# Encoder block on eight cores: output projection, second norm and MLP with features on partitions

### What is the reference?

```python
mod = jax.nn.silu(c) @ w_ada + b_ada
shift1, scale1, gate1, shift2, scale2, gate2 = split(mod, 6)
h = rmsnorm(x, norm1_w) * (1.0 + scale1) + shift1
q, k, v, u, g_a, g_b = split(h @ w_in + b_in)
y_na = neighbourhood_attention(rmsnorm(q), rmsnorm(k), v, rpb) @ w_na_out
y_fn = fourier_mix(u) @ w_fn_out + b_fn_out
merged = sigmoid(g_a) * y_na + sigmoid(g_b) * y_fn
x = x + gate1 * (merged @ w_o)
h2 = rmsnorm(x, norm2_w) * (1.0 + scale2) + shift2
x = x + gate2 * (square(relu(h2 @ w_mlp_in)) @ w_mlp_out)
```

### Which lines change?

The output projection, the second norm and the MLP's down-projection now take the weights as the stationary operand and 512 tokens as the moving one, so that all of them have features on partitions. The inputs gain a transposed copy of the core's own x, and the output is stored transposed. The sum over features of the second norm is a product of the squares with a matrix of ones, which leaves the sum on every partition; VectorE normalizes a block of 512 tokens, and GpSimd applies scale and shift. The gates become one value per partition and are applied in VectorE's residual addition, so `Wo` and the quarters of `w2` are loaded by casting transfers and not scaled. The modulation is computed with the weights stationary and a single moving column. The merge runs token block by token block.

```diff
@@ tensor_program: modulation at the start, and in attention (bank 7, wada2) in the same form
-            e.wait_ge(s_screp, 1)
+            e.wait_ge(s_silu, 1)
             for nb in range(4):
...
-                for kc in range(8):
-                    ins = e.matmul(bank(nb % 2), lhsT=screp[:, kc, :], rhs=wada_buf[nb % 3][:, kc, :],
-                                   start=(kc == 0), stop=(kc == 7))
+                for oc in range(4):
+                    for kc in range(8):
+                        ins = e.matmul(bank(0)[:, nb * 4 + oc:nb * 4 + oc + 1],
+                                       lhsT=wada_buf[nb % 3][:, kc, oc * 128:(oc + 1) * 128], rhs=scb[:, kc:kc + 1],
+                                       start=(kc == 0), stop=(kc == 7))
                 ins.then_inc(s_ada_mm, 1)
@@ tensor_program: merge, output projection, MLP
             for it in range(32):
-                oc, tb = it // 4, it % 4
+                tb, oc = it // 8, it % 8
...
-            e.wait_ge(s_mT, 32)
-            e.wait_ge(s_Wo, 8)
+            e.wait_ge(d_Wo, 16)
+            def norm2_sum(tb):
+                e.wait_ge(s_sqx2, 2 * (tb + 1))
+                if tb >= 2:
+                    e.wait_ge(s_ln2, tb - 1)
+                for kc in range(8):
+                    ins = e.matmul(bank(6 + tb % 2), lhsT=ones, rhs=sqx2[tb % 2][:, kc, :], start=(kc == 0),
+                                   stop=(kc == 7))
+                ins.then_inc(s_ss2, 1)
+            for n in range(32):
+                tb, oc = n // 8, n % 8
+                if oc == 0:
+                    e.wait_ge(s_mT, 8 * (tb + 1))
+                if n >= 6:
+                    e.wait_ge(s_acc, n - 5)
+                for kc in range(8):
+                    ins = e.matmul(bank(n % 6), lhsT=Wo[:, kc, oc * 128:(oc + 1) * 128],
+                                   rhs=mT[:, kc, tb * 512:(tb + 1) * 512], start=(kc == 0), stop=(kc == 7))
                 ins.then_inc(s_wo, 1)
-                if g >= 2:
-                    h2_transpose(g - 2)
+                if tb >= 1 and oc == 4:
+                    norm2_sum(tb - 1)
...
                 for fc in range(8):
                     f = i * 8 + fc
-                    if f >= 2:
-                        e.wait_ge(s_aT, f - 1)
+                    if f >= 4:
+                        e.wait_ge(s_aT, f - 3)
...
+            e.wait_ge(s_acc, 32)
             up(0)
+            norm2_sum(3)
+            e.wait_ge(s_ln2, 4)
             for i in range(16):
                 if i + 1 < 16:
                     up(i + 1)
...
+                for oc in range(8):
+                    n = i * 8 + oc
+                    if n >= 4:
+                        e.wait_ge(s_out, n - 3)
+                    for fc in range(8):
+                        ins = e.matmul(bank(4 + n % 4), lhsT=W2q[qt % 2][:, fc, oc * 128:(oc + 1) * 128],
+                                       rhs=aTq[i % 2][:, fc, :], start=(fc == 0), stop=(fc == 7))
                     ins.then_inc(s_down, 1)
@@ scalar_program
+            for tb in range(4):
+                if tb >= 2:
+                    e.wait_ge(s_ss2, tb - 1)
+                for hf in range(2):
+                    e.wait_ge(s_acc, 8 * tb + 4 * hf + 4)
+                    e.activation(out=sqx2[tb % 2][:, 4 * hf:4 * hf + 4, :], in_=acc[tb][:, 4 * hf:4 * hf + 4, :],
+                                 func=AF.Square).then_inc(s_sqx2, 1)
+                e.wait_ge(s_ss2, tb + 1)
+                if tb >= 2:
+                    e.wait_ge(s_xn2, tb - 1)
+                e.activation(out=rstd2[tb % 2], in_=bank(6 + tb % 2), func=AF.Ln, scale=1.0,
+                             bias=eps1k).then_inc(s_ln2, 1)
+                e.wait_ge(s_ln2, tb + 1)
+                e.activation(out=rstd2[tb % 2], in_=rstd2[tb % 2], func=AF.Exp, scale=-0.5).then_inc(s_rstd2, 1)
+                if tb == 2:
+                    square(0, 8)
+            square(8, 128)
@@ vector_program: start of the modulation; the diagonal sums in attention go likewise
+            e.wait_ge(s_ada_mm, 4)
+            e.tensor_tensor(out=ppx[:, 0:16], in0=bank(0)[:, 0:16], in1=bada_pp[:, 0:16], op=ALU.add).then_inc(s_mod1, 1)
@@ vector_program: second norm and MLP
+            def normalize(tb):
+                e.wait_ge(s_rstd2, tb + 1)
+                if tb >= 1:
+                    e.wait_ge(s_h2T, 8 * tb)
+                e.tensor_tensor(out=xn2, in0=acc[tb], in1=bc(rstd2[tb % 2].unsqueeze(1), [128, 8, 512]),
+                                op=ALU.mult).then_inc(s_xn2, 1)
+            for n in range(32):
+                tb, oc = n // 8, n % 8
+                e.wait_ge(s_wo, n + 1)
+                e.wait_ge(d_xr[tb], 128)
+                e.scalar_tensor_tensor(out=acc[tb][:, oc, :], in0=bank(n % 6), scalar=gate1[:, oc:oc + 1],
+                                       in1=acc[tb][:, oc, :], op0=ALU.mult, op1=ALU.add).then_inc(s_acc, 1)
+                if tb >= 1 and oc == 7:
+                    normalize(tb - 1)
...
             activate(0)
+            normalize(3)
             for i in range(16):
...
+                    e.scalar_tensor_tensor(out=acc[tb][:, oc, :], in0=bank(4 + n % 4), scalar=gate2[:, oc:oc + 1],
+                                           in1=acc[tb][:, oc, :], op0=ALU.mult, op1=ALU.add).then_inc(s_out, 1)
@@ gpsimd_program
             e.dma_start(out=Wfn, in_=wfn_d.rearrange("(a p) n -> p a n", p=128)).then_inc(d_Wfn, 16)
+            e.dma_start(out=Wo, in_=wo_v).then_inc(d_Wo, 16)
...
+            def modulate(tb):
+                e.wait_ge(s_xn2, tb + 1)
+                for kc in range(8):
+                    e.tensor_scalar(out=h2T[:, kc, tb * 512:(tb + 1) * 512], in0=xn2[:, kc, :],
+                                    scalar1=gs2[:, kc:kc + 1], scalar2=sh2[:, kc:kc + 1], op0=ALU.mult,
+                                    op1=ALU.add).then_inc(s_h2T, 1)
+            e.wait_ge(s_gmm, 32)
             load_w1(0)
+            load_w2(0)
+            e.wait_ge(s_mod2, 6)
+            for tb in range(4):
+                modulate(tb)
@@ sync_program
             e.wait_ge(s_f2, 32)
+            for tb in range(4):
+                if tb == 1:
+                    e.wait_ge(s_gmm, 32)
+                if tb == 3:
+                    e.wait_ge(s_t1, 32)
+                    e.wait_ge(s_t2, 32)
+                for oc in range(8):
+                    e.dma_start(out=acc[tb][:, oc, :], in_=xT_v[:, oc, tb * 512:(tb + 1) * 512]).then_inc(d_xr[tb], 16)
```

More of the change, by code:

```diff
@@ L101, in build_program @@
         bada_pp = V(sm + 576, [128, 48], F32)
-        gate1_bc = V(4 * KB, [128, 1024], F32)
-        gate2_bc = V(8 * KB, [128, 1024], F32)
+        gate1 = V(sm + 768, [128, 8], F32)
+        gate2 = V(sm + 800, [128, 8], F32)
+        scb = V(sm + 832, [128, 8], BF16)
+        ones = V(4 * KB, [128, 128], BF16)
         stat = V(12 * KB, [128, 256], F32)
@@ L163, in build_program @@
         sbg = [V(143 * KB, [128, 512], F32), V(145 * KB, [128, 512], F32)]
-        t1 = [V(147 * KB, [128, 512], F32), V(149 * KB, [128, 512], F32)]
-        t2 = [V(151 * KB, [128, 512], F32), V(153 * KB, [128, 512], F32)]
-        stgo = [V(155 * KB, [128, 1024], F32), V(159 * KB, [128, 1024], F32)]
+        t1 = [V(94 * KB, [128, 512], F32), V(96 * KB, [128, 512], F32)]
+        t2 = [V(8 * KB, [128, 512], F32), V(10 * KB, [128, 512], F32)]
         Wo = V(179 * KB, [128, 8, 1024], BF16)
-        xr = [V(163 * KB, [128, 1024], F32), V(167 * KB, [128, 1024], F32)]
-        acc = V(99 * KB, [128, 16, 1024], F32)
+        acc = [V((147, 99, 115, 131)[i] * KB, [128, 8, 512], F32) for i in range(4)]
         W1q = [V(46 * KB, [128, 8, 1024], BF16), V(62 * KB, [128, 8, 1024], BF16)]
         W2q = [V(78 * KB, [128, 8, 1024], BF16), V(163 * KB, [128, 8, 1024], BF16)]
-        stg2 = [V(195 * KB, [128, 1024], F32), V(199 * KB, [128, 1024], F32)]
         h2T = V(14 * KB, [128, 8, 2048], BF16)
-        xs2 = [V(62 * KB + i * 2 * KB, [128, 1024], BF16) for i in range(3)]
-        junk2 = V(68 * KB, [128, 1024], BF16)
-        tmpT2 = V(70 * KB, [128, 8, 128], F32)
+        sqx2 = [V(62 * KB, [128, 8, 512], BF16), V(70 * KB, [128, 8, 512], BF16)]
+        xn2 = V(163 * KB, [128, 8, 512], F32)
+        rstd2 = [V(195 * KB + i * 2 * KB, [128, 512], F32) for i in range(2)]
         aTq = [V(179 * KB, [128, 8, 512], BF16), V(187 * KB, [128, 8, 512], BF16)]
@@ L183, in build_program @@
         wo_v = wo_d.rearrange("(kc p) n -> p kc n", p=128)
+        xT_v = xT_d.rearrange("(oc p) n -> p oc n", p=128)
+        out_v = out_d.rearrange("(oc p) n -> p oc n", p=128)
         w1_v = w1_d.rearrange("(kc p) n -> p kc n", p=128)
@@ L203, in build_program @@
         d_Wfn = sem("d_Wfn")
-        d_stgo = [sem(f"d_stgo{i}") for i in range(2)]
-        d_xr = [sem(f"d_xr{i}") for i in range(2)]
+        d_Wo = sem("d_Wo")
+        d_xr = [sem(f"d_xr{i}") for i in range(4)]
         d_w1 = [sem(f"d_w1_{i}") for i in range(4)]
```

(160 more changed lines are left out.)

110 lines of the change are left out of this document (15 added, 95 removed).

### What does the profiler show before the change?

How to read it: one execution, slowest core, us unless ns; L and a number is a source line. 1 busy time by engine, 2 the same in 40 slices (tenths; PEclk the granted TensorE clock), 3 DMA queues, 4 the chain that set the end, 5 groups by cost and what they waited for, 6 DMA issues and landing times.

```text
span 1400.3 us, 17166 instructions; the slowest of 8 cores (1391.9 to 1400.3 us)
## 1 busy us (share of the span) xinstructions
PE 1099.4 (79%) x5860; PEld 529.1 (38%) x5860; DVE 648.3 (46%) x792; ACT 444.3 (32%) x723; POOL 179.6 (13%) x150
## 2 busy tenths in 40 slices
PE   1255656575780778787499998969999999999998
PEld 0022322232440545455144443434444444444443
DVE  0257666767560556657122222893333333333333
ACT  0245454545103544444122222652111111211120
POOL 2000000000010000001033333226012211400000
PEclk9577867686995565656799999989999999999999
DMA  9911212120149442435700003747031221200112
GB/s 142 188 64 46 75 45 76 43 78 31 25 109 224 72 59 33 61 44 90 139 30 31 30 1 87 215 150 163 18 60 49 72 35 32 84 1 1 60 61 121
DMA packets 44948, 103.20 MB, mean 74 GB/s; under 512 B 5312, under 2 KB 22080, under 8 KB 44224
## 3 DMA queue, kind: packets, MB, share of 16 engines
q0 software_dynamic: 22176, 36.57, 17.6%
q1 hardware_dynamic: 22688, 65.54, 14.4%
HBM read 125.04 MB, written 12.58 MB: 98 GB/s over the span
## 4 chain that ended last, share of the span: by engine, by line
PE 64%; DMA 10%; issue 10%; DVE 9%; ACT 6%; DVEq 0%; POOL 0%; SPq 0%; ACTq 0%; POOLq 0%
PE ps_all L572 16%; PE ps_all L590 16%; PE ps_all L391 4%; PE ps_all L518 4%; PE ps_all L521 4%; PE ps_all L426 4%; DMA arena<-x 4%; DMA arena<-btab 3%; PE ps_all L450 2%; PE ps_all L401 2%; PE ps_all L387 2%; PE ps_all L527 2%; PE ps_all L524 2%; PE ps_all L463 2%; DVE arena L803 2%
## 5 line engine op out<-in xcount | busy, mean ns | idle before, releaser
L572 PE MATMUL ps_all<-arena 128*128 128x512 bf16 x1024 | 231.7, 380 | 4.0 <-DVE arena L931 2.6
L590 PE MATMUL ps_all<-arena 128*128 128x512 bf16 x1024 | 223.5, 379 | 0.0
L725 ACT ACTIVATE arena<-ps_all 128x512 f32<-128x512 f32 x128 | 76.4, 597 | 352.4 <-PE ps_all L572 351.6
L955 DVE SCALAR_TENSOR_TENSOR arena<-ps_all,arena 128x512 bf16<-128x512 f32 x128 | 88.5, 691 | 145.5 <-ACT arena L725 145.5
L572 PEld LDWEIGHTS ps_all<-arena 128*128 128x128 bf16 x1024 | 94.5, 97 | 138.7 <-issue 41.1
L590 PEld LDWEIGHTS ps_all<-arena 128*128 128x128 bf16 x1024 | 100.2, 98 | 120.8
L968 DVE TENSOR_TENSOR arena<-ps_all,arena 128x1024 f32<-128x1024 f32 x64 | 78.4, 1224 | 140.0 <-PE ps_all L590 140.0
L654 ACT ACTIVATE arena<-ps_all 128x640 bf16<-128x640 f32 x128 | 89.4, 704 | 87.2 <-PE ps_all L426 76.9
L426 PE MATMUL ps_all<-arena 64*128 64x128 bf16 x640 | 82.7, 285 | 43.5 <-ACT arena L654 41.8
L818 DVE SCALAR_TENSOR_TENSOR arena<-arena 128x512 bf16<-128x512 f32 (+1 forms) x36 | 81.0, 2293 | 55.9 <-ACT arena L640 55.9
L833 DVE TENSOR_TENSOR arena<-arena 128x640 bf16<-128x640 bf16 x128 | 63.8, 511 | 91.1 <-ACT arena L654 89.2
(11 more groups left out here) (111 smaller groups left out, 1239.7 us busy)
## 6 DMA issues: line engine op xcount, KB each, us to landing
arena<-x SPq DMA_DIRECT2D x50, 512.0 KB, 3.6
arena<-w SPq DMA_DIRECT2D x32, 512.0 KB, 4.0
arena<-w_ada POOLq DMA_DIRECT2D x12, 1024.0 KB, 10.6
arena<-w_in POOLq DMA_DIRECT2D x16, 512.0 KB, 20.5
arena<-w POOLq DMA_DIRECT2D x32, 256.0 KB, 9.9
out<-arena SPq DMA_DIRECT2D x16, 512.0 KB, 2.7
fscr<-arena SPq DMA_DIRECT2D x64, 64.0 KB, 2.0
arena<-fscr SPq DMA_DIRECT2D x4, 1024.0 KB, 19.9
```

What stands on the lines that cost most here:

```text
L572: ins = e.matmul(bank(f % 2), lhsT=W1q[qt % 2][:, kc, fc * 128:(fc + 1) * 128], rhs=h2T[:, kc, tb * 512:(tb + 1) * 512], start=(kc == 0), ...
L590: ins = e.matmul(PS[2 + n % 2][:, half * 512:(half + 1) * 512], lhsT=aTq[i % 2][:, fc, tl * 128:(tl + 1) * 128], rhs=W2q[qt % 2][:, fc, ha ...
L955: e.scalar_tensor_tensor(out=aTq[i % 2][:, fc, :], in0=bank(f % 2), scalar=0.0, in1=sqf[f % 2], op0=ALU.is_gt, op1=ALU.mult).then_inc(s_aT, 1)
```

### What were the times without the change?

| what | value |
|---|---|
| median of 3 runs (1402.45 to 1424.79) | 1405.63 us |
| the profiled execution | 1401.82 us |
| its span on the slowest core | 1400.3 us |
| TensorE busy in the span | 1099.4 us, 79% |
| VectorE, ScalarE, GpSimd busy | 648.3, 444.3, 179.6 us |

### Did it help?

The kernel now needs 1.8% less time.

The kernel after the change takes 1378.11 us (median of 4 runs, 1377.57 to 1379.95), against 1403.04 us for the kernel before in the same comparison: a ratio of 0.982, with a 95% interval of 0.9801 to 0.9839. It is 25 us, or 1.8%, faster. Some executions of any kernel run longer at a lower clock on some cores; the medians leave these out (one of the four before, 1424.79 us), and because some of cores 4 to 7 show this in most of the experiments (their MLP took 3 to 27 us longer), stages there are read from cores 0 to 3.

A forecast was written before the change was run, and what follows sets the result against it. Between gated merge and MLP, TensorE was taken to be held by other engines. Net 7 us there, 3 at the start, 3 in attention and 3 from banks, less 2 at w_fn: 14 us off 1405.6, so 1391 us, range 1372 to 1408.

The forecast's parts named there:

- the class: Whole kernel: chances 0.21 faster by over 2%, 0.69 within 2%, 0.10 slower.
- the MLP's four banks: In the MLP: four banks for each half were to gain 3 us.
- The output projection with its earlier start: Between merge and MLP: 60.4 us of products, starting about 1.5 us earlier, reach the MLP some 17 us sooner.
- the start: Between the last modulation product and first x load: evictions and diagonal sums nearly go, gaining 3 us.
- the wait for weights: At the w_fn load, for which TensorE waits 20.1 us: a larger x load beside it loses 2 us.
- The slow case: Narrow products at 0.2 us (24 us in attention), gate weights 6 us later, second norm held 10 us: about 1428 us.
- the late gate weights: Part of the slower ending: the gate weights come 6 us later.
- perhaps 3 us: In attention: modulation loses its VectorE sums but turns 64 products of 599 ns into 256 narrow ones, gaining perhaps 3 us.
- its fear of 0.2 us for each: In attention: each narrow product might take 0.2 us at the lower clock, 24 us in all.
- the late norm: After the MLP's first up-projection: TensorE waits about 8 us for the last block's squares (4.2 us), eight products and a logarithm.
- The 2 us: Inside the MLP: two normalizations of about 6.6 us each hold VectorE while it should empty banks, losing 2 us.

### Why was the prediction right or wrong?

**The sum.** Predicted were 1391 us (1372 to 1408) and most likely a change within 2%; measured were 1378.1 us and a ratio of 0.982. The direction and the class were right. The sum of terms was not: 14 us were forecast and 25 came. By the medians of the stages, attention gave 17.8 us and not 3, and the MLP's four banks gave 10.8 and not 3. The output projection with its earlier start gave 13.7 us (11.8, and 1.9 from a shorter merge) and not 17, the start lost 1.4 and did not gain 3, and the wait for weights lost 6.3 and not 2. That these errors ran both ways and partly cancelled is luck, and it helped to keep the time inside the range. The slow case asked for 0.2 us for each narrow product, gate weights 6 us later and a second norm held for 10 us; its parts, 40 us, make about 1431 us on top of 1391, not 1428. Of the three only the late gate weights came.

**The main cause: narrow modulation products in attention.** The prediction gave attention "perhaps 3 us", since 64 products of 512 columns became 256 of one column. This is the step that failed. Attention became 17.8 us shorter (238.8 to 221.0 us, medians of eight cores). With the narrow products alone put into the old kernel it took 225.8 us and the kernel 0.9895 of its time; with only the wide products put back into the new kernel it took 235.3 us, and the kernel's gain over the old one was 0.4% (on another chip) and not 1.8%. Eight times, eight wide products stood in TensorE's queue for about 3.4 us ahead of the scores that the softmax waits for; 32 narrow ones take 1.0 us there. The first such group in the old kernel, on core 3: the wide products, the next scores, and the exponential on ScalarE that waited for them (start us, us, engine, line; in square brackets the engine's idle time just before and what ended it):

```profile
469.90 3.46 PE L463 MATMUL ps_all<-arena 128*128 128x512 bf16 x8
...
473.29 0.45 PE L426 MATMUL ps_all<-arena 64*128 64x128 bf16 x5
...
473.89 0.70 ACT L654 ACTIVATE arena<-ps_all 128x640 bf16<-128x640 f32 x1 [3.33 <-PE ps_all L426]
```

The first group in the new kernel, on core 1:

```profile
473.16 0.99 PEld L447 LDWEIGHTS ps_all<-arena 128*128 128x128 bf16 x32
473.17 0.70 ACT L631 ACTIVATE arena<-ps_all 128x640 bf16<-128x640 f32 x1 [0.33 <-PE ps_all L413]
473.22 1.02 PE L447 MATMUL ps_all<-arena 128*128 128x1 bf16 x32
474.04 0.49 DVE L791 TENSOR_TENSOR arena<-arena 128x640 bf16<-128x640 bf16 x1 [0.54 <-ACT arena L631]
474.17 0.45 PEld L413 LDWEIGHTS ps_all<-arena 64*128 64x128 bf16 x5
474.17 0.71 PE L413 MATMUL ps_all<-arena 64*128 64x128 bf16 x5
...
475.04 0.70 ACT L631 ACTIVATE arena<-ps_all 128x640 bf16<-128x640 f32 x1 [1.16 <-PE ps_all L413]
```

ScalarE now waits 1.16 us where it waited 3.33 us. Eight groups at 2.4 us less would be 19 us, an estimate from these rows; the two runs show 13.0 and 14.3 us, and no run shows where the difference went. The prediction gave no price for a narrow product except in its fear of 0.2 us for each; 32 loads and products in 1.0 us make 32 ns. The rest of attention's gain, 4.8 us by the run with the narrow products alone and 3.5 us by the run with the wide ones put back, is what is left for the removed sums and copies, which were not removed alone.

The Trainium skill bears on this in "TensorE: Matmul & The Clock Gate": its section "LDWEIGHTS (loading the stationary operand)" counts columns over 1.2 in ns, 107 ns for 128 columns, by which 32 loads one after the other would take 3.4 us. The trace agrees for one load, shown with 106 ns in the mean, but not for 32 in a row: they overlap and take 0.99 us, and the measurement decides. The table in its section "Back-to-back issue gap", given for the higher clock, has an issue floor of about 25 ns up to 64 columns; the 32 ns of this trace, at the lower clock, are near it.

**The output projection.** The prediction said that the MLP would be reached 17 us sooner: 280 products at the pace of the MLP (60.4 us), 4 us for slow first products and draining, and a start 1.5 us earlier. The stage took 63.6 us on every core, so this step was right. The gain was sized from one core, the slowest there: its 80.4 us fell by 16.9 us, while the median core, with 75.4 us before, gained 11.8 us. The stage on core 3 of the old kernel and core 1 of the new one (from:to, length, then busy us of PE, PEld, DVE, ACT, POOL, the granted TensorE clock, DMA share, GB/s):

```profile
863.60:944.00 80.40, 67.21 (x384) 33.08 (x385) 62.24 (x48) 45.90 (x81) 23.91 (x16) 0.92 0.65 184
```

```profile
857.30:920.85 63.55, 62.27 (x280) 27.74 (x281) 32.33 (x35) 16.48 (x13) 21.53 (x33) 0.97 0.75 164
```

TensorE is now busy for 62.3 of 63.6 us of the stage, where it was for 67.2 of 80.4, and VectorE for 32.3 us instead of 62.2. The loads of x were not the reason on the median core: with x loaded without the two buffers the old stage kept its 73 to 77 us. How the gain divides between the transposes (10.2 us of TensorE) and the waits on VectorE and ScalarE was not tried apart.

**The MLP.** The prediction took 10 us lost at the late norm (8 us in which TensorE waits for the last block's squares, sum and logarithm, and 2 us in which VectorE normalizes while it should empty banks) and 3 us gained from four banks, 7 us longer in all; the length did not change (451.5 to 451.3 us). The wait was sized well: from the end of the first up-projection at 934.84 to the second's start at 943.67 are 8.8 us. The 2 us came out as 1.7 us (the second up-projection takes 15.51 us in place of 13.81), but the mechanism was another, and the match is luck. TensorE was busy without a pause from 943.67 on, so it waited for no bank, and VectorE's normalization took 4.4 us and not 6.6. The products were slower: after TensorE's idle times of 4.6 and 1.2 us around the sum, its granted clock was 0.75 in the mean of the first 6.3 us (columns as above):

```profile
943.67:950.00 6.33, 6.33 (x23) 2.55 (x24) 5.36 (x3) 1.56 (x3) 1.20 (x2) 0.75 0.00 0
```

The banks were mis-sized: with two banks again the MLP takes 462.1 us, so they are worth 10.8 us, not 3. The old kernel lost 0.44 us in every pair of an up and a down block (28.07 us against 27.63), besides longer waits at some of them, and the prediction put no such rows under its 3 us.

**The gate weights.** Two microseconds of loss were forecast for the larger x load beside w_fn; the stage became 6.3 us longer. With that load held back until w_fn had landed, the stage fell to 35.4 us by the median of four cores, while holding back w_o left 43.0. The term had the right cause and a third of its size: w_fn's transfer took 28.3 us in place of 21.2 on the slowest core of each kernel, and 15.8 us with the x load held back. The Trainium skill, "DMA: Bandwidth & Descriptors", section "Issuing engines are not separate DMA queues", says that transfers of all issuing engines interleave on the same 16 DMA engines. The runs agree: x is issued by SyncE and w_fn by GpSimd, and w_fn takes 15.8 us without the x load beside it and 28.3 us with it.

**The start.** Three microseconds were forecast from the shorter chain behind the modulation; none reached attention, which began 1.4 us later. The step itself was right: between the last modulation product and the first x load now lie 1.0 us, not 4.4, and on the slowest core of each kernel the load was issued at 40.2 us and not at 48.8 us. But it then stood on the chain for 16.0 us in place of 10.0, beside the weight loads for the projection; that these slowed it was not tried. On core 3 the projection's blocks began 4.4 us sooner (76.8 us, not 81.2). The stage gave more than that back: the blocks took 276.3 us in place of 273.2, and from their end to attention it took 64.7 us in place of 61.3, at a granted clock of 0.92 in place of 0.97. Why both were longer stays open.

### What carries over to other kernels?

A matrix times one vector can go on TensorE with the matrix stationary and the vector moving: here 32 such products took 1.0 us where eight products of 512 columns took 3.4 us, and the result lay on partitions without masks and sums. Price a product that sits in the queue of a latency-bound stage by the time for which it holds the queue, not by its engine's busy share. When a change moves or deepens loads, look at what lands next to them: an early x load, not needed until some 200 us later (issued at 656 us, used from 859), cost 6 to 9 us because the next stage waited for weights that shared the DMA engines.

### What was not expected of the hardware?

With narrow products TensorE stayed at a lower clock in attention. The granted clock was 0.57 with wide products (core 0 of the old kernel, first line) and 0.51, close to the level of 1.2 GHz, in the new one (second line); with the narrow products alone it was 0.51, and with the wide ones put back 0.59.

```profile
418.00:656.90 238.90, 156.38 (x1408) 101.69 (x1408) 119.37 (x228) 105.86 (x140) 15.37 (x24) 0.57 0.43 81
```

```profile
416.80:636.10 219.30, 146.46 (x1600) 107.17 (x1601) 110.44 (x214) 104.30 (x136) 15.07 (x24) 0.51 0.47 88
```

With wide products a group of five scores took 0.71 us just before a wide group and 0.45 us soon after it; with narrow ones it takes 0.71 us on both sides. Attention became shorter all the same, by 17.8 us: the 3.4 us of waiting cost more than the faster scores gave back.

A product of one column with its own 128x128 weights took 32 ns at this lower clock, back to back, though each product alone is shown with 166 ns and each weight load with 106 ns.
